# A hybrid decoder layer: the sample rows' state products moved between passes of the mixer, first blocks loaded a stage earlier

### Which function is being tuned?

```python
# sample rows (gated_delta_recurrent), one position
S = S * exp(g); kv = einsum('bhd,bhde->bhe', k, S)
delta = (v - kv) * beta
S = S + einsum('bhd,bhe->bhde', k, delta)
o = einsum('bhd,bhde->bhe', q, S)
# both groups
o_a = rmsnorm(o, o_norm_g) * silu(gate)
y = concatenate([o_a, o_b], -1) @ w_o
x = x + y
x = x + square(relu(rmsnorm(x) @ w_up)) @ w_down
```

### Which lines change?

- The states' products of the sample rows run after pass 3 instead of pass 1 (`STATES_PASS`); VectorE's delta and outputs, ScalarE's copy of delta and the transpose of delta follow in pass 4. TensorE waits for the x1 rows of chunk 1 first, which free the bank.
- Two of the four state loads are issued in the projection's last tile, into a room that is free there; the other two after the loads of pass 2's tiles, so behind W_o.
- The inverse blocks of chunk 0 (`T64`, `N21`) are loaded in the projection's last tile; VectorE builds U for chunk 0 from them at the start of the mixer.
- The first two tiles of W_o are cut inside pass 1 on ScalarE and after it on GpSimd (low part); VectorE makes the other six low parts.
- In the first pass ScalarE makes the decay (with its exponentials) last instead of early; the load of pass 1's decay row comes after that pass's other tiles.

```diff
...
-    first_loaded = sem("first_loaded")
+    first_loaded, inverse_loaded, states_loaded = sem("first_loaded"), sem("inverse_loaded"), sem("first_states_loaded")
...
+
+            def load_first_inverse():
+                keys.store_blocks(eng, 1)
+                eng.wait_ge(c.tb_stored, 32)
+                blocks_of = io["t_dram"].rearrange("(b h c) (i j) -> b c i h j", b=2, h=H, j=HALF)
+                at = slice(5 * HW, 5 * HW + H * HALF)
+                for b in range(2):
+                    eng.dma_start(heads(c.xn_room[b * HALF:(b + 1) * HALF, at]), blocks_of[b, 0]).then_inc(inverse_loaded, 16)
+                eng.dma_start(c.xn_room[HALF:P, 6 * HW:6 * HW + H * HALF], io["n21_dram"][0]).then_inc(inverse_loaded, 16)
+                eng.wait_ge(s_conv_made, 1)
+                rooms = c.ab_room[:, 0:NHB // 2 * P].rearrange("p (n v) -> p n v", v=P)
+                for h in range(H // 2):
+                    eng.dma_start(rooms[:, h * NS:(h + 1) * NS, :],
+                                  io["state_delta"][0, :, h].rearrange("b k v -> k b v")).then_inc(states_loaded, 16)
...
                     g_sp(eng, 2)
+                if t == NT - 1:
+                    load_first_inverse()
                 kind, f = kind_of(t), TILES[t]
...
-            keys.store_blocks(eng, 1)
             eng.wait_ge(first_loaded, 16 * 4)
+            eng.wait_ge(inverse_loaded, 16 * 3)
+            eng.wait_ge(states_loaded, 16 * (H // 2))
             eng.wait_ge(cols_loaded, 64)
...
     def load_states(self, sp):
-        for half in range(2):
-            heads_of = slice(half * H // 2, (half + 1) * H // 2)
-            for h in range(half * H // 2, (half + 1) * H // 2):
-                at = (h % (H // 2)) * NS
-                sp.dma_start(self.states[half][:, at:at + NS, :],
-                             self.io["state_delta"][0, :, h].rearrange("b k v -> k b v")).then_inc(self.s["states_loaded"], 16)
+        for h in range(H // 2):
+            sp.sem_inc(self.s["states_loaded"], 16)
+        for h in range(H // 2, H):
+            at = (h % (H // 2)) * NS
+            sp.dma_start(self.states[1][:, at:at + NS, :],
+                         self.io["state_delta"][0, :, h].rearrange("b k v -> k b v")).then_inc(self.s["states_loaded"], 16)
 
...
+    def dve_products(self, dve):
+        dve.tensor_tensor(self.prod[:], self.q, self.k, ALU.mult).then_inc(self.s["prod_made"], 1)
+
     def dve_norms(self, dve):
...
-        dve.tensor_tensor(self.prod[:], self.q, self.k, ALU.mult).then_inc(s["prod_made"], 1)
...
+WO_POOL = 2
+STATES_PASS = 3
...
-            pe.wait_ge(wo_lo_made, (H, KT)[part])
+            pe.wait_ge(wo_lo_first, WO_POOL)
+            pe.wait_ge(wo_lo_made, (H, KT)[part] - WO_POOL)
         if (o, half, part) == (0, 0, 0):
 
             pe.wait_ge(rows.s["qkd_made"], 1)
         if (o, half, part) == (0, 1, 0):
+            pe.wait_ge(rows.s["rows_copied"], 2)
+        if (o, half, part) == (STATES_PASS - 2 + 1, 1, 0):
+            rows.pe_delta(pe)
             pe.wait_ge(rows.s["delta_copied"], 1)
...
         if O:
             pe_out(pe, o, 0, 0)
-        if o == 0:
-            rows.pe_delta(pe)
...
         if n >= 3:
             x1_add(dve, n - 3, 1)
+        if n == STATES_PASS + 1:
+            rows.dve_delta(dve)
+            rows.dve_outputs(dve)
...
             if f == 0:
-                dve.wait_ge(s["zeroed"], 3)
-            build_u(dve, f)
-            if f == 0:
                 rows.dve_rows(dve)
+            else:
+                build_u(dve, f)
...
             act.activation(oT_hi[o % 2][:, 0:H, :], heads(oa[:]), ACT.Copy).then_inc(s["oTa_hi"], 1)
+        if n == STATES_PASS + 1:
+            rows.act_delta(act)
         if n >= 3:
...
-        if f == 0:
-            decay(act, f)
         if L:
...
             ins.then_inc(s["o_squared"], 1)
+        if n == 1:
+            cut_w_o_hi(act, 0)
         if F:
             act.wait_ge(s["pt_k"], f + 1)
             for h in range(H):
                 ins = act.activation(head(kd[f % 2], h), head(bE, h), ACT.Copy, scale=ga[:, f, 4, h:h + 1])
             ins.then_inc(s["kd_made"], 1)
+            if n == 1:
+                cut_w_o_hi(act, 1)
             act.wait_ge(s["pt_b"], f + 1)
...
+        if f == 0:
+            decay(act, f)
...
-            if f == 0:
-                sp.wait_ge(c.tb_stored, 32)
...
-            for loaded in ("v_loaded", "gate_loaded0", "qt_loaded0", "kt_loaded"):
+            for loaded in ("v_loaded", "gate_loaded0", "qt_loaded0", "kt_loaded", "t64_loaded0", "t64_loaded0", "n21_loaded0"):
                 sp.sem_inc(s[loaded], 16)
-        for part in (decay, gmlp_rows, inverse) if f == 0 else (decay, values, keys_tile, queries, inverse, gmlp_rows) if f == 1 else (inverse, queries, decay, keys_tile, values, gmlp_rows):
+        for part in (decay, gmlp_rows) if f == 0 else (values, keys_tile, queries, inverse, gmlp_rows, decay) if f == 1 else (inverse, queries, decay, keys_tile, values, gmlp_rows):
             part()
...
-        wait(sp, wo_lo_made, k - WO_ROOMS + 1)
+        if k - WO_ROOMS < WO_POOL:
+            wait(sp, wo_lo_first, k - WO_ROOMS + 1)
+        else:
+            sp.wait_ge(wo_lo_made, k - WO_ROOMS + 1 - WO_POOL)
         at = WO_ORDER[k] * P
         sp.dma_start(wo_raw[k % WO_ROOMS], io["w_o"][0, at:at + P, :]).then_inc(wo_loaded[k % WO_ROOMS], 16)
...
+    def cut_w_o_lo(eng, k):
+        eng.wait_ge(wo_hi_made, k + 1)
+        eng.tensor_tensor(c.wo_lo[:, WO_ORDER[k], :], wo_raw[k % WO_ROOMS], c.wo_hi[:, WO_ORDER[k], :].bitcast(F32),
+                          ALU.subtract).then_inc(wo_lo_first if k < WO_POOL else wo_lo_made, 1)
...
                 if n == 0:
 
-                    rows.load_states(sp)
                     for k in range(KT):
                         load_w_o(sp, k)
+                if n == 1:
+                    rows.load_states(sp)
...
-                if n == 1:
+                if n == STATES_PASS:
+                    pe.wait_ge(s["x1_made"], 2 * (STATES_PASS - 2) + 2)
                     rows.pe_kv(pe)
...
+            rows.dve_products(dve)
+            dve.wait_ge(s["t64_loaded0"], 32)
+            dve.wait_ge(s["zeroed"], 3)
+            build_u(dve, 0)
             rows.dve_norms(dve)
             for n in range(PASSES + 1):
...
-                    for k in range(KT):
+                    for k in range(WO_POOL, KT):
                         cut_w_o_lo(dve, k)
-                    rows.dve_delta(dve)
-                    rows.dve_outputs(dve)
-                if n == 2:
+                if n == STATES_PASS + 1:
                     rows.dve_low(dve)
...
                 if n == 1:
-                    for k in range(KT):
+                    for k in range(WO_POOL, KT):
                         cut_w_o_hi(act, k)
-                    rows.act_delta(act)
-                if n == 2:
+                if n == STATES_PASS + 1:
                     rows.act_outputs(act)
...
+                if n == 1:
+                    for k in range(WO_POOL):
+                        cut_w_o_lo(pool, k)
...
```

More of the change, by code:

```diff
@@ L1136, in mix @@
     x1_squared, x1_ms_made, x1_refined = sem("x1_squared"), sem("x1_ms_made"), sem("x1_refined")
-    wo_hi_made, wo_lo_made = sem("wo_hi_made"), sem("wo_lo_made")
+    wo_hi_made, wo_lo_made, wo_lo_first = sem("wo_hi_made"), sem("wo_lo_made"), sem("wo_lo_first")
     bX, bY, bO, bD, bE, bF, bG, bH = (b[:, :] for b in psum)
@@ L1543, in residual @@
             if r < 2:
-                sp.wait_ge(wo_lo_made, KT - 2 + 2 * r)
+                sp.wait_ge(wo_lo_first, WO_POOL)
+                sp.wait_ge(wo_lo_made, KT - 2 + 2 * r - WO_POOL)
             wait(sp, s["x1_made"], 2 * (r - 1))
@@ L1606, in cut_w_o_hi @@
         act.activation(c.wo_hi[:, WO_ORDER[k], :], wo_raw[k % WO_ROOMS], ACT.Copy).then_inc(wo_hi_made, 1)
-    def cut_w_o_lo(dve, k):
-        dve.wait_ge(wo_hi_made, k + 1)
-        dve.tensor_tensor(c.wo_lo[:, WO_ORDER[k], :], wo_raw[k % WO_ROOMS], c.wo_hi[:, WO_ORDER[k], :].bitcast(F32), ALU.subtract).then_inc(wo_lo_made, 1)
+    def cut_w_o_lo(eng, k):
+        eng.wait_ge(wo_hi_made, k + 1)
+        eng.tensor_tensor(c.wo_lo[:, WO_ORDER[k], :], wo_raw[k % WO_ROOMS], c.wo_hi[:, WO_ORDER[k], :].bitcast(F32),
+                          ALU.subtract).then_inc(wo_lo_first if k < WO_POOL else wo_lo_made, 1)
     with nc.Block() as block:
```

### Where does the old version spend its time?

How to read it: one execution, slowest core, us unless ns; L and a number is a source line. 1 busy time by engine, 2 the same in 40 slices (tenths; PEclk the granted TensorE clock), 3 DMA queues, 4 the chain that set the end, 5 groups by cost and what they waited for, 6 DMA issues and landing times.

```text
span 2350.2 us, 34043 instructions
## 1 busy us (share of the span) xinstructions
PE 2284.8 (97%) x12644; PEld 2083.6 (89%) x12644; DVE 1567.8 (67%) x2312; ACT 1003.7 (43%) x1969; POOL 764.7 (33%) x654
## 2 busy tenths in 40 slices
PE   7999999999899999989999999999999999999996
PEld 5999999999888888779999999999887878787875
DVE  6535564487676565687657645644777987887788
ACT  5333332211243444266667667766522322232225
POOL 4000001000112121264463643434543443444335
PEclk9999999999889999999999999999999999999998
DMA  5022434322665445538644533464432313231303
GB/s 182 29 82 79 114 89 142 116 99 72 198 186 158 141 136 154 171 121 244 206 149 147 166 127 120 145 201 140 182 139 81 99 45 99 81 99 36 99 28 144
DMA packets 303911, 296.64 MB, mean 126 GB/s; under 512 B 41196, under 2 KB 243152, under 8 KB 300412
## 3 DMA queue, kind: packets, MB, share of 16 engines
q1 hardware_dynamic: 303748, 294.48, 39.8%
HBM read 205.08 MB, written 89.44 MB: 125 GB/s over the span
## 4 chain that ended last, share of the span: by engine, by line
PE 53%; DVE 3%; ACT 1%; issue 1%; DVEq 0%; ACTq 0%
PE bank L120 17%; PE bank L121 17%; PE bank L122 17%; PE bank L2777 1%; DVE f_acc L2660 1%; PE bank L2861 1%; PE bank L2859 1%; DVE f_up_cut L2576 0%; DVE f_h_cut L2580 0%; DVE f_acc L2650 0%; DVE f_z_cut L2630 0%; DVE xn L2611 0%; DVE f_part L2617 0%; ACT f_h_cut L2351 0%; PE bank L2800 0%
## 5 line engine op out<-in xcount | busy, mean ns | idle before, releaser
L120 PE MATMUL bank<-f_h_cut,f_up_cut 128*128 128x344 f32 x1344 | 431.5, 321 | 6.4 <-DVE f_part L2617 3.4
L121 PE MATMUL bank<-f_h_cut,f_up_cut 128*128 128x344 f32 x1344 | 431.2, 321 | 0.0
L122 PE MATMUL bank<-f_h_cut,f_up_cut 128*128 128x344 f32 x1344 | 429.0, 319 | 0.0
L120 PE MATMUL bank<-f_dn_cut,f_z_cut 128*128 128x512 f32 x896 | 351.0, 392 | 5.0 <-ACT f_z L2394 2.8
L121 PE MATMUL bank<-f_dn_cut,f_z_cut 128*128 128x512 f32 x896 | 350.1, 391 | 0.0
L122 PE MATMUL bank<-f_dn_cut,f_z_cut 128*128 128x512 f32 x896 | 350.1, 391 | 0.0
L2650 DVE TENSOR_TENSOR f_acc<-bank,f_acc 128x1024 f32<-128x1024 f32 x224 | 269.8, 1218 | 103.1 <-PE bank L122 102.9
L120 PE MATMUL bank<-h_hi,w_lo 128*128 128x412 f32 (+1 forms) x960 | 336.7, 351 | 0.0
L121 PE MATMUL bank<-h_lo,w_hi 128*128 128x412 f32 (+1 forms) x960 | 335.9, 350 | 0.0
L122 PE MATMUL bank<-h_hi,w_hi 128*128 128x412 f32 (+1 forms) x960 | 335.8, 350 | 0.0
L120 PEld LDWEIGHTS bank<-f_h_cut,f_up_cut 128*128 128x128 f32 x1344 | 252.4, 188 | 10.0 <-DVE f_up_cut L2576 7.7
(11 more groups left out here) (463 smaller groups left out, 4105.1 us busy)
## 6 DMA issues: line engine op xcount, KB each, us to landing
z_dram<-f_z SPq DMA_DIRECT2D x96, 344.0 KB, 2.2
p_dram<-ffn_gains SPq DMA_DIRECT2D x24, 1024.0 KB, 4.6
xn<-z_dram SPq DMA_DIRECT2D x44, 512.0 KB, 3.7
f_dn_raw<-in_w_down_dram SPq DMA_DIRECT2D x32, 512.0 KB, 6.5
up_raw<-in_w_up_dram SPq DMA_DIRECT2D x25, 512.0 KB, 4.1
up_raw<-in_w_in_dram SPq DMA_DIRECT2D x24, 512.0 KB, 5.7
f_up_raw<-in_w_up_dram SPq DMA_DIRECT2D x24, 512.0 KB, 4.4
f_up_raw<-in_w_up_dram SPq DMA_DIRECT2D x40, 256.0 KB, 4.6
```

The lines of the kernel that those rows point to most:

```text
L120: pe.matmul(out, wl, xh, start=start and k == 0, stop=False, skip_group_check=skip)
L121: pe.matmul(out, wh, xl, start=False, stop=False, skip_group_check=skip)
L122: last = pe.matmul(out, wh, xh, start=False, stop=stop and k == n - 1, skip_group_check=skip)
```

### How fast was the old version?

| | before |
|---|---|
| median of 3 runs | 2351.12 us (2350.37 to 2352.02) |
| the profiled execution, time | 2351.88 us |
| its span | 2350.2 us |
| TensorE busy | 2284.8 us (97%) |
| VectorE busy | 1567.8 us (67%) |
| ScalarE busy | 1003.7 us (43%) |
| GpSimd busy | 764.7 us (33%) |
| mean DMA rate | 126 GB/s |

### What did the forecast say?

It took TensorE as the bound in the steady mixer, loads and VectorE in passes 0 to 2. With 12 us paid and 10.5 gained, +1.5 us, it predicted 2352.5 us, between 2344 and 2360.

### What happened to the run time?

The kernel now needs 0.88% more time.

| | before | after |
|---|---|---|
| median | 2351.12 us (2347.86 to 2352.02, 5 runs) | 2369.93 us (2367.58 to 2374.19, 5 runs) |
| the profiled execution, time | 2351.88 us | 2374.19 us |
| its span | 2350.2 us | 2372.5 us |
| TensorE busy | 2284.8 us (97%) | 2295.6 us (97%) |
| VectorE busy | 1567.8 us (67%) | 1565.6 us (66%) |

The change made the kernel slower by 18.8 us: ratio 1.0088, 95% interval 1.0076 to 1.0099. The profiled execution of after is the slowest of its five, 4.3 us above the median, and so its trace shows somewhat more than the median does.

A forecast was written before the change was run, and what follows sets the result against it.

The forecast's parts named there:

- the sum: Whole kernel: 12 us paid against 10.5 us gained, a net of +1.5 us.
- 10.5 us won in the mixer's first passes: Passes 0 to 2: pass 2's R starts near 660 instead of 670.84, about 10.5 us gained.
- 12 us paid after pass 3: Passes 3 and 4: 8.5 us for the states' matmuls, 1.5 us for x1, 2 us for waits in pass 4.
- a gain of 3 to 5 us from earlier W_o cuts: Before pass 2: W_o cuts end 3 to 5 us earlier, without 2 MB of states ahead and two tiles cut elsewhere.
- The states' products lay mostly in time in which TensorE would have waited: Old place: the states' matmuls (5.26 and 6.97 us) lay mostly in time TensorE would have waited for W_o.
- 8.5 us for the matmuls, up to 12 if the clock falls: After pass 3: the 64 states' matmuls cost 7 us at a held clock, up to 12 if it falls; 8.5 taken.
- all that the sum gave to x1 and to the waits in pass 4: TensorE waits 1.5 us for x1 ahead of the states' matmuls and 2 us in pass 4.
- 2 us in pass 4, for delta's copy and for R behind VectorE: Pass 4: TensorE waits for delta's copy, then for R behind VectorE's 6.6 us; estimated at 2 us.
- VectorE's 6.6 us: VectorE's delta work, which made pass 2's R 6.6 us later, moves to pass 4 ahead of R there.
- R starts near 660 instead of 670.84: Pass 2: R starts near 660 as delta leaves (6.6 us) and W_o cuts end 3 to 5 us earlier.
- The 2.77 us of waiting for U: Pass 0: the early load removes the 2.77 us wait for U, part of the 3 to 5 us from earlier cuts.

### Why was the prediction wrong?

The prediction put the sum at +1.5 us: 10.5 us won in the mixer's first passes, 12 us paid after pass 3. By the medians it was 18.8 us; by the traces, one execution each, 5.4 us were won and 25.9 paid. That the products are paid for in a stream without a gap was foreseen. What failed is the price: 8.5 us for the matmuls (13.4 measured), 2 us for the wait in pass 4 (5.5 measured, by another path), nothing for the low clock behind both (4.2 measured), and on the other side a gain of 3 to 5 us from earlier W_o cuts, of which this trace shows none.

**The main cause.** The sample rows' 64 states' matmuls, with all that hangs on them, were taken from a place where TensorE had to wait for the output weights anyway, and put into a pipeline in which it was busy 40.00 us of 40.00 at the full clock (680 to 720 us, before). With that move alone the kernel took 2370.23 us; with the change's early loads, early U and moved cuts, but the products left in their place, it took 2351.9 us, against 2351.1 us before and 2369.93 us with the whole change. On TensorE, from the chunk MLP's matmuls of pass 3 to those of pass 4, 21.23 us grew to 47.14 us: 13.4 us for the products, 2.0 us of waiting for x1 ahead of them, 5.9 us for delta's transpose and the wait for its copy, 4.2 us for W_o matmuls at the low clock.

**"The states' products lay mostly in time in which TensorE would have waited": right.** With the move alone TensorE waited 7.8 us for the W_o cuts at the place which the products had left, and the whole change shows 7.39 us of idle time there. Of the products' own 12 us, 7.4 to 7.8 us turned into waiting, and W_o's matmuls began only 2.9 us earlier (657.07 against 659.92).

**"8.5 us for the matmuls, up to 12 if the clock falls": too low.** They took 13.4 us. Before the change the first 32 still began at the full clock (5.26 us against 6.97 for the second 32); now the granted clock was 0.52 from 705 to 710 us and 0.50 to 720, behind 2.04 us in which TensorE had stood idle. The upper bound was read from the stretch before, where part had run fast, and so wasn't one; twice the 6.97 us of the second 32, 13.9 us, would have been. The cause of the 13.4 us is the low clock during this stream: with matmuls of 128 columns instead of two, on the same weights, the stream took 7.2 us at a granted clock of 1.00 and the kernel 2362.71 us, 7.2 us less. The idle time ahead isn't needed for the fall: with eight other matmuls in its place the first 32 products ran at the full clock (3.87 us) and the second 32 at the low one (6.97 us); the time was 2368.71 us, not told apart from the change's. The Trainium skill ("TensorE: Matmul & The Clock Gate", "What's actually happening") has the clock at one of two rates, 1.2 or 2.4 GHz, chosen by how busy the engine was. The trace agrees on the two levels, 0.50 and 1.00. The profile's busy time doesn't tell which of them holds: it was 5.00 us of 5.00 at 0.50 in this stream, and also at 1.00 with the 128 columns.

**A term left out: the clock behind the matmuls.** The sum priced the fall for the products alone. W_o's two halves in pass 4 took 4.68 and 5.29 us instead of 2.9: 4.2 us, more than all that the sum gave to x1 and to the waits in pass 4 (3.5 us). The first half follows the products: behind those with 128 columns it took 2.9 us. The second follows the wait for delta's copy: with that wait shortened to 0.58 us it took 2.9 us, and with the 128 columns but the wait as it was it ran at the low clock again (0.50 from 720 to 725 us).

**"2 us in pass 4, for delta's copy and for R behind VectorE": mis-sized, and for another reason.** TensorE waited 5.5 us for the copy, and not for R (the first step of the pass's recurrence on VectorE). Delta's copy on ScalarE stood, in program order, behind the high part of `oT`, which is made from `oa`, and VectorE makes `oa` only after the sample rows' outputs and R. With the copy put first the wait was 0.58 us and the kernel took 2364.89 us, 5.0 us less. The prediction counted VectorE's 6.6 us and did not read the order on ScalarE. VectorE's own 6.6 us hide nearly whole: with the copy first TensorE waited 0.21 us for what comes behind them in pass 4, and pass 5 came some 0.5 us late.

**"R starts near 660 instead of 670.84": half right.** It started at 664.33, 6.5 us earlier. That is the length of the delta and the outputs, as forecast. The further 3 to 5 us, from W_o cuts that end earlier, did not come in this execution: the cuts ended at 664.41 us, before at 664.35. VectorE began them 3.5 us later, for the most part because it waited 1.2 us longer for ScalarE, which had two cuts to make first, and because GpSimd, whose cuts took 2.35 us each where VectorE's take 1.21, held up an instruction of VectorE for 1.8 us. The last two tiles can be loaded only into rooms that VectorE's first cuts set free, so their loads went out 1.2 us later than before, and ScalarE stood idle for 4.54 and 1.59 us until they had landed. The prediction counted the states' bytes ahead of W_o and not the rooms.

In two of the four other traces with the same first passes the cuts ended at 661.37 and 662.06 us, counted from the mixer's start 2.0 and 2.3 us earlier than before, so that part of this term did come there. In those two TensorE was back at the full clock sooner (1.00 and 0.88 on the mean from 635 to 640 us, against 0.50); whether that is the reason isn't shown. The 2.77 us of waiting for U went away, but 1.92 us of waiting for GpSimd's mask came (behind an operation that needs the decay, now made last), and pass 1's chunk MLP began only 0.3 us earlier (638.20 against 638.51). Behind it the wait for `xs` grew from 0.67 to 1.60 us. With the products left in their place and all states that are loaded in the mixer ahead of W_o, these other parts brought nothing that can be told: 2351.9 us, ratio 1.0004 (0.9995 to 1.0013).

**What is left.** With the matmuls of 128 columns and the copy first the kernel took 2359.22 us, still 8 us more than before: 8.8 us for the matmuls, 2.05 us for x1, 0.58 us for the copy, less the 5.4 us won, which makes 6.0 of it. The clock alone doesn't explain it: where it held throughout, these matmuls and the wait for x1 took 9.2 us (7.2 and 2.05), against 5.2 to 7.6 us won in the first passes, counted from the mixer's start in five traces. The two repairs save 5.0 and 7.2 us alone and 10.7 together, so they are nearly separate terms. The wait for x1 was not taken away by itself, since the bank that it frees is the one that the products need. In the profiled execution another 1.2 us arise at the end of the mixer, where the granted clock fell (0.59 from 995 to 1000 us; before it stood at 1.00 in the same matmuls). The trace of the whole change shows the same fall (0.56 from 1005 to 1010 us), those with 128 columns alone and with the copy first alone don't; why it comes in some executions is open.

### What carries over to other kernels?

Before moving work out of a slow stage, ask what the engine would do there without it: here TensorE waited 7 to 8 us at the same place, while in the steady passes each microsecond of TensorE's own work was paid in full. Price moved matmuls at the lowest clock that a trace shows for that very stream, and add the matmuls behind them until the clock is back. Where a small operation is moved into another pass, read its place in every engine's program order: a copy behind an operation that waits for a long chain makes its reader wait for the chain.

### What did the runs show of the hardware?

The granted clock fell to half while TensorE counted as busy 5.00 us of 5.00: in a stream of 64 fp32 matmuls with two columns, with 2.04 us of idle time ahead (0.52 in the stream's first 5 us) and without (3.87 us for the first 32, 6.97 us for the second). With nothing idle ahead it was 0.83 in the stretch from 705 to 710 us and 0.50 in the next 5 us. The same 64 matmuls with 128 columns took 7.2 us instead of 13.4, at a granted clock of 1.00; in another execution the clock fell in them too (0.66 on the mean from 705 to 710 us), came back to 1.00 within them, and they took 8.8 us.

While GpSimd cut a W_o tile (647.55 to 649.89 us), an instruction of VectorE on 5 columns lasted from 647.93 to 649.92, 1.99 us; before the change, with GpSimd idle, it lasted 0.17 us. The Trainium skill ("SBUF — State Buffer", "SBUF: two separate sides") says that the two engines share a pair of ports that one instruction holds for its whole length, while the other engine's blocks; of VectorE's instructions it names those with two inputs from SBUF and those in a mode that uses two ports. The trace agrees on the blocking: VectorE's instruction ended 0.03 us after GpSimd's. It has one input, and no trace shows in which mode it ran. An instruction of VectorE on one column, also beside GpSimd's cut (from 647.75 us), took its usual 0.15 us.
